# Grouping the transposes of a projection's column blocks: five groups of one tile, or groups of two, two and one

**Trace summary.** One profiled execution on the slowest core, in us unless ns is written; L12 is line 12 of the kernel. 1 busy time (PEld: TensorE's weight loads), 2 busy tenths in 40 slices (PEclk: granted clock), 3 DMA queues, 4 the chain that ended last, 5 costly groups with the idle time before them and its releaser, 6 DMA issues.

```text
span 1600.7 us, 29055 instructions
## 1 busy us (share of the span) xinstructions
PE 1571.3 (98%) x10196; PEld 1376.4 (86%) x10196; DVE 1074.4 (67%) x1847; ACT 684.8 (43%) x1280; POOL 403.0 (25%) x505
## 2 busy tenths in 40 slices
PE   8999999899999999999999999989999999999998
PEld 6878886689999999999888789867899999999997
DVE  4445357428978888888644552674399888878885
ACT  4223337316544444444433233563265444444442
POOL 1113100004433333333112140000044333333330
PEclk9999999999999999999999999999999999999999
DMA  7213443822222223222242226356213322222222
GB/s 228 80 55 84 149 148 141 308 80 67 79 79 87 83 81 91 90 87 71 77 106 66 72 80 191 106 201 235 89 57 106 88 85 88 80 79 79 79 77 73
DMA packets 118872, 168.06 MB, mean 105 GB/s; under 512 B 28261, under 2 KB 80175, under 8 KB 114624
## 3 DMA queue, kind: packets, MB, share of 16 engines
q1 hardware_dynamic: 118648, 166.95, 33.6%
q10 hardware_dynamic: 146, 0.07, 0.0%
HBM read 157.11 MB, written 9.89 MB: 104 GB/s over the span
## 4 chain that ended last, share of the span: by engine, by line
PE 91%; DMA 3%; DVE 3%; issue 1%; ACT 1%; DVEq 0%; POOL 0%; POOLq 0%; SPq 0%; ACTq 0%
PE bank L2202 87%; PE bank L2264 5%; DMA kbo<-in_cache_fox_k 1%; DMA kb<-in_cache_fox_k 1%; DVE pf L1875 0%; DVE pf L1862 0%; DVE hlo L1526 0%; DMA raw<-in_w_in 0%; DVE xn L1554 0%; DMA raw<-in_w_gate 0%; DVE wlo L1502 0%; DVE gulo L1526 0%; ACT xn L1194 0%; DVE x L1989 0%; POOL small L966 0%
## 5 line engine op out<-in xcount | busy, mean ns | idle before, releaser
L2202 PE MATMUL bank<-whi,hhi 128*128 128x512 f32 x560 | 225.1, 402 | 1.2 <-DVE hlo L1526 0.6
L2202 PE MATMUL bank<-whi,hlo 128*128 128x512 f32 x560 | 219.2, 391 | 0.0
L2202 PE MATMUL bank<-wlo,hhi 128*128 128x512 f32 x560 | 218.8, 391 | 0.0
L2202 PE MATMUL bank<-hhi,whi 128*128 128x320 f32 x640 | 198.7, 310 | 0.8 <-DVE hlo L1526 0.8
L2202 PE MATMUL bank<-hhi,wlo 128*128 128x320 f32 x640 | 197.8, 309 | 0.0
L2202 PE MATMUL bank<-hlo,whi 128*128 128x320 f32 x640 | 197.6, 309 | 0.0
L1502 DVE TENSOR_TENSOR wlo<-raw,whi 128x1024 fp32r<-128x1024 f32 x80 | 99.9, 1249 | 109.4 <-ACT whi L1121 108.0
L2202 PE MATMUL bank<-whi,guhi 128*128 128x512 f32 x440 | 171.7, 390 | 0.4 <-DVE gulo L1526 0.4
L2202 PE MATMUL bank<-wlo,guhi 128*128 128x512 f32 x440 | 171.3, 389 | 0.0
L2202 PE MATMUL bank<-whi,gulo 128*128 128x512 f32 x440 | 171.2, 389 | 0.0
L1989 DVE TENSOR_TENSOR x<-x,bank 128x512 f32<-128x512 f32 x220 | 142.9, 681 | 29.2 <-PE bank L2202 27.2
(11 more groups left out here) (304 smaller groups left out, 3613.6 us busy)
## 6 DMA issues: line engine op xcount, KB each, us to landing
raw<-in_w_in SPq DMA_DIRECT2D x52, 512.0 KB, 3.7
raw<-in_w_gate SPq DMA_DIRECT2D x44, 512.0 KB, 3.8
raw<-in_w_down SPq DMA_DIRECT2D x44, 512.0 KB, 3.6
vb<-in_cache_fox_v SPq DMA_DIRECT2D x16, 1024.0 KB, 9.9
raw<-in_w_up SPq DMA_DIRECT2D x24, 512.0 KB, 3.8
gains<-in_w_up SPq DMA_DIRECT2D x20, 512.0 KB, 3.8
raw<-in_w_out SPq DMA_DIRECT2D x16, 512.0 KB, 5.7
kb<-in_cache_fox_k SPq DMA_DIRECT2D x8, 1024.0 KB, 9.6
```

Of the source, the lines that this page charges most:

```text
L2202: return pe.matmul(out, lhsT=lhsT, rhs=rhs, start=start, stop=stop, skip_group_check=True)
```

**Old kernel.**

- median of 3 runs: 1602.38 us (1602.22 to 1604.08)
- the profiled execution's own time: 1602.51 us
- its span in the profile: 1600.7 us
- TensorE busy (matmul): 1571.3 us, 98%
- VectorE, ScalarE, GpSimd busy: 1074.4, 684.8, 403.0 us
- chain that ended last, by engine: PE 91%, DMA 3%, DVE 3%, issue 1%, ACT 1%
- granted TensorE clock, mean: 0.999

**Computes.**

```python
h = _rms_norm(x, norm_mix)
proj = h @ w_in
rq, rk, rv, rg, fq, fk, fv, fl, cb, cc, ch = jnp.split(proj, split_at, axis=-1)
q = _rotary(rq.reshape(b, s, RET_HEADS, RET_HEAD_DIM), pos).astype(f32)
k = _rotary(rk.reshape(b, s, RET_HEADS, RET_HEAD_DIM), pos).astype(f32) * RET_HEAD_DIM ** -0.5
...
fqh = _rms_norm(fq.reshape(b, s, FOX_HEADS, FOX_HEAD_DIM), fox_q_gain)
fkh = _rms_norm(fk.reshape(b, s, FOX_HEADS, FOX_HEAD_DIM), fox_k_gain)
...
x = x + jnp.concatenate([o_ret, o_fox, o_conv], axis=-1) @ w_out
h2 = _rms_norm(x, norm_ffn)
...
x = x + (jax.nn.silu(gate_c) * (h2 @ w_up)) @ w_down
```

**Change tried.** The transposes of tiles 0 and 1 stand together after tiles 0 and 1 of slab 2, and those of tiles 2 and 3 together after tiles 0 and 1 of slab 3. Tile 4 stays at the end. The banks stay as they were.

```diff
-CHUNK_PARTS = ((0, 0, 3, None), (1, 0, 3, None), (0, 3, TT, None), (1, 3, TT, 0), (2, 0, 2, 1), (2, 2, TT, 2), (3, 0, 2, 3),
-               (3, 2, TT, 4))
+CHUNK_PARTS = ((0, 0, 3, ()), (1, 0, 3, ()), (0, 3, TT, ()), (1, 3, TT, ()), (2, 0, 2, (0, 1)), (2, 2, TT, ()),
+               (3, 0, 2, (2, 3)), (3, 2, TT, (4,)))
 TURN_BANKS = {"rt": (5, 5, 6, 6, 7), "qT": (7, 7, 2, 2, 1), "kT": (0, 5, 6, 0, 5)}
...
-                for i, t0, t1, t in CHUNK_PARTS:
+                for i, t0, t1, turned in CHUNK_PARTS:
                     tm_slab(C0 + 4 * c + i, i, i == 3, (hhi, hlo), 2, 2 * i, [("c", c, t_) for t_ in range(TT)], l,
                             tiles=range(t0, t1))
-                    if t is not None:
+                    for t in turned:
                         ready_(t)
                         turn(name, n2[:, t % 2, :], t, l)
```

**After the run.** Run time went up by 0.93%.

The changed kernel takes 1618.24 us (median of 6 runs, 1616.76 to 1622.3) against 1602.72 us (1600.33 to 1607.17, 6 runs) for the kernel before: ratio 1.0093, 95% interval 1.0078 to 1.0108. By the medians it is 15.5 us slower, over twice the 7 us that were forecast. The ratio compares the runs of both kernels and is not the quotient of the medians; by it the loss is 14.9 us.

A forecast was written before the change was run, and what follows sets the result against it. The prediction took TensorE to bound the kernel where the change acts. It summed plus 8 us for bank waits and minus 0.7 us for fewer transpose groups to 1609.5 us, range 1607 to 1612.5.

The forecast's parts named there:

- TensorE sets the end there, and the loss is not absorbed later: Where the change acts: TensorE, 98% busy, bounds the kernel; nothing downstream absorbs its loss, as its progress releases later loads.
- In the retention and query blocks both tiles of a pair share a bank, and the second waits for ScalarE's copy of the first: 8 waits of 1.0 us: `rt` and `qT`: second tile's transposes wait for the copy out; two pairs in each block, two layers, 8 us.
- In the keys' block the two tiles have different banks, so they pay nothing: `kT`: the tiles of each pair are turned in different banks, so no bank wait is added.
- The lower parts of the slabs come later but in time: Slab 3's low part: VectorE done about 4.7 us after the pair's start, TensorE needs it at about 5.0; no further wait.
- Fewer groups save 0.09 us each, 0.7 us in all: Transpose groups: two fewer per block, three blocks, two layers; 12 switches of 0.09 us, at most 1.1 us, taken as 0.7.

**Why the prediction was wrong.**

The forecast was 1609.5 us (range 1607 to 1612.5), slower by 7; the kernel took 1618.24, slower by 15.5. (The forecast's own terms, plus 8 and minus 0.7, add up to 1609.7.) The main cause is TensorE waiting, within ten of the twelve pairs, for the PSUM bank of the second tile. In the profiled execution, whose span grew by 14.8 us, these waits cost 12.3 us: 7.5 in the blocks that turn the retention's tiles and the queries, 4.8 in the block that turns the keys, which the forecast had at nothing. A fall of TensorE's clock behind one of them added 1.6 us.

- **TensorE sets the end there, and the loss is not absorbed later.** Right. The 13.9 us that these blocks lost are found again in the span, which grew by 14.8.
- **In the retention and query blocks both tiles of a pair share a bank, and the second waits for ScalarE's copy of the first: 8 waits of 1.0 us.** Right, and the size nearly so: 0.78 us of idle time, 0.94 us for a pair, 7.5 us in all. With pairs in these two blocks alone the kernel took 1610.38 us against 1604.08 for the kernel before measured beside it, ratio 1.0043, 6.9 us. With six matmuls put between the two tiles of every pair, the kernel took 1605.72 us, ratio 1.0015, and both blocks fell back to within 0.04 us of before.
- **In the keys' block the two tiles have different banks, so they pay nothing.** This is the step that failed. It holds for the second pair, tiles 2 and 3, which didn't wait, but not for the first. I compared the banks of the turned tiles with each other, and not with those that the projection's own tiles still hold. Bank 5, of tile 1, still held tile 3 of the keys, and VectorE empties it only after it has written tile 2, for which it needs tile 0 turned. That cost a wait of 2.25 us in each layer, 2.4 us by the block. With pairs in the keys' block alone the kernel took 1612.45 us, ratio 1.0055, 8.8 us; with the 6.9 us of the other two blocks that makes 15.7, and the change lost 14.9 by its ratio. With all pairs as in the change, but the keys' tile 1 moved to bank 0, which it shares with tile 0, the wait was 0.78 us, and the kernel took 1612.94 us, ratio 1.0052 to before instead of 1.0093.
- **The lower parts of the slabs come later but in time.** Right: I put VectorE's work behind the pair at 4.7 us and TensorE's need at 5.0. In the queries' block the slab was ready 4.6 us after the pair's start. In the keys' it was ready at 179.69, 5.35 us after; TensorE came to it at 181.8, as it had itself been held up. No matmul of a slab waited. But that very list of VectorE's steps contained the scaling of tile 3, which reads it out of bank 5, and its end is what releases the bank. I used it for the slab alone.
- **Fewer groups save 0.09 us each, 0.7 us in all.** Wrong, though small; they save nothing. Eight transposes together, the keys' second pair, take 0.88 us of TensorE (184.51 us to the start of the second matmul behind them at 185.62, less 0.23 for the first), exactly twice the 0.44 us of a single group. What I took for a switch is the end of the transposes' own time, at 0.11 us each.
- **The clock was not in the sum.** Behind the wait of 2.25 us in layer 1 the granted clock fell to 0.51 of full for about 3.4 us, and the matmuls there started every 0.43 us instead of 0.23. It followed the 2.25 us wait in one layer of two, both in the change and with the pairs in the keys alone, and in no trace the waits of 0.78 or 0.87 us. The Trainium skill, page "TensorE: Matmul & The Clock Gate", section "What's actually happening", describes a gate that lets through half or all of TensorE's clock by how busy it has lately been, with two states, 1.2 and 2.4 GHz; the traces show these two levels. The same page of the Trainium skill, "TensorE: Matmul & The Clock Gate", section "Wait — 56ns, not 53.3ns?", gives 426.7 ns from start to start for 512 columns at the lower level, and the trace's 0.43 us agrees.

In the timed runs the change is 15.5 us slower by the medians (12.5 to 17.3 by the interval), and the profiled execution's span by 14.8. The runs that were not traced still have a mean granted clock, and it tells that the falls are not a matter of one trace. All ten runs with the 2.25 us wait (the change, and pairs in the keys alone) have 0.995 to 0.998, 0.9964 on average. The 33 runs without it (the kernel before, and the three with pairs elsewhere alone, with tile 1 in bank 0, and with matmuls between the tiles) have 0.997 to 1.000, 0.9983 on average. As an estimate from these two figures, 0.0019 of 1618 us, the change loses up to 3 us more to the clock in a run than those without the wait; with the 12.3 us of waits and the 1602.72 us of before that makes 1618.0. Not all of it falls in the keys' block. The stretch in which the cached keys arrive was 1.4 us longer in layer 0 of the change and 0.2 us shorter in layer 1; the clock falls there in both layers of the change's trace (0.55 granted from 294.8 to 298.3 us in layer 0), and in layer 1 alone in the trace of before. Why it falls there in one trace and not in another is open.

What no run settles is how the changed kernel would do if the second tile had a bank that nobody holds. The plan of the banks has none in any of the three blocks: five of the eight are taken by the block that TensorE computes meanwhile, and three by the last tiles of the one that is being turned.

**What to carry to other kernels.**

When two jobs move together, look up the last holder of the second job's buffer, over all uses of that buffer and not only among the jobs moved, and follow what must happen before it lets go. If the first job is in that chain, the second one waits for the whole of it, and a bank shared with its neighbour can be the shorter wait (0.78 us against 2.25). Work that doesn't need the buffer, put between two jobs on it, is what makes one buffer enough: here six matmuls, 1.4 us, between the two tiles hid the copy of 0.6 us wholly.

**What the runs showed of the hardware.**

From the end of the instruction that empties a bank to the start of the transposes that waited for it took 0.14 us, for ScalarE (68.43 to 68.57) and VectorE (177.05 to 177.19) alike. Transposes of 128 x 128 cost TensorE 0.11 us each, in a group of four (0.44 us) or of eight (0.88), so their grouping by itself is worth nothing. And a gap of 2.25 us in an otherwise full TensorE was followed, in two of the four cases traced, by 3.4 us at half the clock; in the change that cost 1.6 us on top of the wait. None of the 26 gaps of 0.78 us and the two of 0.87 was.
